# Two-block transformer kernel: the next weight slab is split ahead of a feed-forward's last gated product, and the rotary tables are made after the first feed-forward step

**Profiler page.** The page is one execution under the profiler, slowest core; times in us unless marked ns, Lnnn a source line. Parts: engine busy times, 40 slices in busy tenths (PEclk is TensorE's granted clock), DMA queues, the critical chain, the costliest instruction groups (busy, mean ns, idle before and its releaser), DMA issues.

```text
span 2229.5 us, 33727 instructions
## 1 busy us (share of the span) xinstructions
PE 2152.7 (97%) x13574; PEld 1925.2 (86%) x13574; DVE 1444.5 (65%) x1967; ACT 1002.8 (45%) x1404; POOL 38.7 (2%) x43
## 2 busy tenths in 40 slices
PE   7999999999999989999999999899999999989998
PEld 6888998889888888888888889778888888978887
DVE  6777777777877547674465458965447456667444
ACT  3433554334433455443453446454445434555443
POOL 0000000000000000000000000000000000001000
PEclk9999999999999999999999999999999999999999
DMA  8777445876776331355545543225554553425552
GB/s 339 280 297 290 169 170 197 319 294 231 283 294 252 141 141 55 133 209 187 188 153 188 187 151 114 76 76 208 183 174 170 175 186 129 152 76 172 187 184 80
DMA packets 75610, 417.54 MB, mean 187 GB/s; under 512 B 5888, under 2 KB 6016, under 8 KB 51840
## 3 DMA queue, kind: packets, MB, share of 16 engines
q1 hardware_dynamic: 75520, 416.27, 51.6%
HBM read 415.20 MB, written 1.05 MB: 187 GB/s over the span
## 4 chain that ended last, share of the span: by engine, by line
PE 82%; DVE 12%; ACT 3%; issue 1%; DMA 1%; POOL 0%; SPq 0%; DVEq 0%; ACTq 0%
PE AB L693 13%; PE AB L695 13%; PE AB L694 13%; PE Y L281 8%; PE Y L283 8%; PE Y L282 8%; DVE lo L1900 3%; DVE qT L2639 3%; PE M L640 2%; PE N L736 2%; PE AB L281 2%; PE AB L282 2%; PE AB L283 2%; PE M L583 1%; ACT hi L1392 1%
## 5 line engine op out<-in xcount | busy, mean ns | idle before, releaser
L1900 DVE TENSOR_TENSOR lo<-raw,hi 128x2048 fp32r<-128x2048 f32 x310 | 709.7, 2290 | 481.4 <-ACT hi L1392 481.0
L1392 ACT ACTIVATE hi<-raw 128x2048 fp32r<-128x2048 f32 x322 | 614.0, 1912 | 551.4 <-PE Y L283 264.4
L693 PE MATMUL AB<-hi,h_hi 128*128 128x512 f32 x1280 | 506.4, 396 | 3.3 <-DVE lo L1900 3.3
L695 PE MATMUL AB<-hi,h_lo 128*128 128x512 f32 x1280 | 499.2, 390 | 0.0
L694 PE MATMUL AB<-lo,h_hi 128*128 128x512 f32 x1280 | 499.1, 390 | 0.0
L281 PE MATMUL Y<-g_hi,hi 128*128 128x256 f32 x1304 | 369.5, 283 | 0.0
L283 PE MATMUL Y<-g_hi,lo 128*128 128x256 f32 x1304 | 369.0, 283 | 0.0
L282 PE MATMUL Y<-g_lo,hi 128*128 128x256 f32 x1304 | 369.0, 283 | 0.0
L693 PEld LDWEIGHTS AB<-hi,h_hi 128*128 128x128 f32 x1280 | 240.9, 188 | 51.4 <-DVE lo L1900 3.8
L695 PEld LDWEIGHTS AB<-hi,h_lo 128*128 128x128 f32 x1280 | 240.6, 188 | 50.3
L694 PEld LDWEIGHTS AB<-lo,h_hi 128*128 128x128 f32 x1280 | 241.1, 188 | 47.7
(11 more groups left out here) (408 smaller groups left out, 2960.0 us busy)
## 6 DMA issues: line engine op xcount, KB each, us to landing
raw<-slabs SPq DMA_DIRECT2D x322, 1024.0 KB, 5.0
ada_raw<-ada SPq DMA_DIRECT2D x34, 2048.0 KB, 7.8
ada_raw<-ada SPq DMA_DIRECT2D x2, 1024.0 KB, 14.8
kT<-ada SPq DMA_DIRECT2D x1, 1024.0 KB, 10.1
vt<-ada SPq DMA_DIRECT2D x1, 1024.0 KB, 12.1
x<-x_t SPq DMA_DIRECT2D x1, 1024.0 KB, 14.1
out_t<-x SPq DMA_DIRECT2D x4, 256.0 KB, 2.5
vec<-vectors SPq DMA_DIRECT2D x1, 462.0 KB, 3.6
```

The costliest lines, as they stand in the source:

```text
L693: nc.tensor.matmul(out_, h_hi[:, k, at], w_hi, start=start, stop=False)
L695: return nc.tensor.matmul(out_, h_lo[:, k, at], w_hi, start=False, stop=stop)
L1392: nc.scalar.activation(hi[slot][:, :], raw[slot][:, :], ACT.Copy).then_inc(hi_done[slot], 1)
L1900: nc.vector.tensor_tensor(lo[slot][:, :], raw[slot][:, :], hi[slot][:, :].bitcast(F32), ALU.subtract).then_inc(lo_done[slot], 1)
```

**Old kernel.**

- time, median of 3: 2231.72 us
- profiled execution, its own time: 2231.32 us
- its span: 2229.5 us
- PE busy: 2152.7 us (97%)
- DVE busy: 1444.5 us (65%)
- ACT busy: 1002.8 us (45%)
- POOL busy: 38.7 us (2%)
- `lo` differences, L1900: 310 of 2290 ns
- `hi` roundings, L1392: 322 of 1912 ns
- chain that ended last: PE 82%, DVE 12%, ACT 3%

**Computes.**

```python
# first block, layer l (adaptive gains and gates from c)
h = modulate(x, norm_g[l, 0], sh1, sc1)
x = x + 0.5 * g1[:, None] * swiglu(h, ff_w13[l, 0], ff_w2[l, 0])
h = modulate(x, norm_g[l, 1], sh2, sc2)
x = x + g2[:, None] * mixer(h)              # l=0: convolution + MLA (rotary tables), l=1: NSA
h = modulate(x, norm_g[l, 2], sh3, sc3)
x = x + 0.5 * g3[:, None] * swiglu(h, ff_w13[l, 1], ff_w2[l, 1])
# ... after two layers x = rms_norm(x, final_g)
# second block, layer i (norm before and after each part)
def _half_ffn(x, g_pre, g_post, w_gate, w_up, w_down):
    h = _rmsnorm(x, g_pre)
    f = (jax.nn.silu(h @ w_gate) * (h @ w_up)) @ w_down
    return x + 0.5 * _rmsnorm(f, g_post)
# mixers there: i=0 conformer convolution, i=1 differential attention
```

**Modification.** Three places change. In the feed-forward, ScalarE rounds the next slab between silu and the rounding of the last gated product, and the second next slab after the square-root table is loaded, as before. VectorE takes the first of these differences between the gate product and z_lo, and no longer at the start of `add` behind a feed-forward. In the first feed-forward, ScalarE makes the rotary tables (two Sin instructions, with a table load) after its first step and no longer before it.

```diff
             def ffn(f):        # ScalarE
                 next_slab()
                 next_slab()
                 next_slab()
-                if f == 0:
-                    rope_tables()
...
                 step(1, y_tok[:, :, A], (j0 - 1) % 3, (j0 - 1) // 3 + 1, first=True)
+                if f == 0:
+                    rope_tables()
                 with act.Fori(2, NSTEP - 1) as i:
                     step(i, ab_tok[:, :, A], sb_, i + nb)
                 step(NSTEP - 1, ab_tok[:, :, A], sb_, NSTEP - 1 + nb, a=False)
                 j = c["slab"] - 2
                 next_slab()
                 silu_of(ab_tok[:, :, A], j % 3, j // 3 + 1)
+                n_ahead = min(2, NSLAB - c["slab"])
+                if n_ahead:
+                    next_slab()
                 g_split(g0 + NSTEP - 1, z_hi)
                 if f >= 4:
                     c.take("stat")
                 sqrt_table()
-                ahead()
+                if n_ahead:
+                    next_slab()
+                c["ahead"] = n_ahead
...
             def ffn(f):        # VectorE
                 next_slab()
                 gated(g0 + NSTEP - 1, ab_tok[:, :, B])
+                if c["slab"] < NSLAB:
+                    split(c["slab"] % 3, c["slab"] // 3)
                 gate_lo(g0 + NSTEP - 1, z_hi, z_lo)
...
             def add(n):        # VectorE, behind a feed-forward
                 else:
-                    first_low()
                     gates_()
                     out_of(0)
                     out_of(1)
```

**Forecast.** The prediction took TensorE to bound the kernel nearly everywhere, except at the end of a feed-forward. Its terms, ends and rotary tables, summed as 2231.7 - 4.1 - 2.7 = 2224.9 us, range 2221.5 to 2228.

**After the run.** The edit hardly moved the run time (-0.34%).

The changed kernel takes 2224.03 us (median of 8 runs, 2221.15 to 2233.81) against 2231.72 us in the same session (8 runs, 2229.83 to 2234.38): ratio 0.9966, 95% interval 0.9954 to 0.9978, or 7.7 us less (4.9 to 10.3 by the interval). The profiled execution has a span of 2222.2 us, 7.3 less than before.

The account below looks back on a forecast made before the run.

Parts of the forecast that it names:

- the ends: Feed-forward ends: four before the sandwich-norm block give 0.8 us each, about 1.3 at two with modulation columns; 4.1 us off.
- the first step: First feed-forward's first step: silu and rounding start some 4 us earlier, removing TensorE's whole 2.8 us wait; 2.7 us off.
- The wait: First feed-forward's first step: silu waits for Sin and two table loads; TensorE waits 2.8 us for the slab difference behind it.
- the three later ends: Later feed-forward ends: they wait for ScalarE's own squares of the last bank and give nothing.
- z_lo, now behind the difference, would still be in time: Feed-forward end: z_lo done near 1127.9, TensorE wants it near 1128.5, so no new wait.

**Why the prediction was right, and where it was not.**

The forecast was 2224.9 us, faster, and 2224.03 was measured. The total is right, in part by luck: of its two terms the ends came out right in the trace, the first step was put 1.9 us too small, and losses of about the same size were not forecast.

**Main cause.** Some 4.5 of the 7.7 us come from the first step of the first feed-forward. With the rotary tables moved and nothing else, the kernel took 2227.46 us for 2231.98 (ratio 0.9976, 0.9966 to 0.9985). Before, silu stood behind Sin on ScalarE, the next slab's rounding and difference came behind silu, TensorE waited 2.8 us for that difference and then ran at half clock. The rest is put down to the ends of the first four feed-forwards: from z_hi, the rounding of the last gated product, to the root of the next norm it took 11.77 us at the fourth and takes 10.87.

**The first step was put at 2.7 us, the length of TensorE's wait. That term was mis-sized: it is 4.6 in the trace.** From start to start the hold-up was 3.1 us. Behind it TensorE ran at the lower of its two clock levels, 1.2 instead of 2.4 GHz, from 60.3 to 63.4 us (granted clock 0.57 over 60 to 64 us). Products came every 0.43 us, not every 0.23, and this cost 1.5 us more. The page of the profile with its 40 slices shows nothing of it. With the wait left in place and TensorE kept busy by 12 products of zeros, the granted clock stayed 1.00 and the work behind took 1.5 us less, though the time of that whole kernel, 2231.78 us for 2231.98, did not show it: half clock in its second mixer took 1.6 us back. The Trainium skill, "TensorE: Matmul & The Clock Gate", What's actually happening, says that a hardware block halves the array's clock according to how busy the array has recently been. By that rule a wait can cost more than its length, and this trace agrees, with 1.5 us behind a wait of 2.8.

**The wait was explained by Sin and two table loads ahead of silu. That reading of the rows was not exact.** One of the two loads ran in idle time (47.49 to 48.77 us). ScalarE then sat idle for 4.35 us, until VectorE had the angles for Sin at 53.12; Sin took 0.9 us and the load for silu 1.28, and silu ran at 55.36. In the changed kernel it runs at 51.26, 4.1 us earlier, as forecast.

**The ends were put at 0.8 us each, and 1.3 at the two where modulation columns stand in the last step: some 4.1 in all. In the trace they gave 1.1, 1.1, 0.9 and 0.9, 4.0 in all.** The reasoning held: VectorE had nearly caught up with the banks of Y, so most of the 2.3 us of the difference had been hidden (the last pair of residual sums, counted from z_hi, came only 0.1 us earlier), and only the late chain of squares, pair sums and products with ones was won. That the three later ends give nothing also held: from z_hi to the root it is 10.87 us there in both kernels.

**It was expected that z_lo, now behind the difference, would still be in time.** It was: at the fourth end it ran from 1120.12 to 1120.80, 0.8 us before the first product that takes it (1121.58), and TensorE had no wait for it. Before it was done 1.5 us ahead; the least that is left at any end is 0.5.

**The two moves at the ends were taken as one. They are not.** With VectorE's difference put back to the start of the residual sums and ScalarE's rounding left early, the kernel took 2224.39 us, the same as with both, and from z_hi to the root it was again 10.87 us. What had been late was the rounding, behind z_hi and the load of the square-root table.

**What was given back was not forecast.** In the first mixer the changed kernel met half clock (granted 0.56 and 0.58 over 326 to 330 us), where the kernel before, with as much idle time just ahead, had full clock; this cost 1.5 us, and 0.4 more went in the third mixer. Products of zeros in the short waits of the first mixer brought the clock there back to 1.00. So errors nearly cancelled in the profiled execution: 1.9 too little for the first step, 1.9 of losses left out, and 0.3 of an earlier start and 0.2 in the second mixer that no step of the forecast had; its span is 7.3 us shorter, for a forecast of 6.8.

**How much of the ends' gain is in the measured time stays open.** On top of the moved tables they gave 3.4 us by the medians (2224.03 for 2227.46), but the intervals of the two kernels overlap (0.9954 to 0.9978 and 0.9966 to 0.9985). With the ends changed and the rotary tables left, the kernel took 2232.24 us for 2231.98, nothing gained, though its trace had all four shorter ends; in the profiled execution TensorE at half clock in the second mixer (0.62 over 890 to 898 and 0.61 over 902 to 906 us, against 0.79 and 1.00) took 2.9 us back, and six of its ten executions had a mean clock of 0.990 or less, against 2 of 31. The ends together with 12 filler products in the first step took 2229.45 us, not clear of nothing gained (ratio 0.9978 to 1.0002). In the profiled executions, the half clock that went from the first step came up at a new place in the changed kernel (first mixer), with the tables alone and with the filler products alone (second mixer), and at none with the ends and the filler products together. Why it falls on one place in one kernel and on another in the next was not found.

**What to carry to other kernels.**

Price a wait of TensorE with the granted clock of the windows behind it, not with its length alone: one of 2.8 us cost some 4.6 here. When two engines hand work to each other, look for the first of them that is late: an early rounding on ScalarE gave the whole gain of the ends in the trace, and an early difference on VectorE added nothing to it. A gain of 1 to 4 us that the trace shows at its place can be missing from the time of a 2.2 ms kernel, since stretches at half clock that cost 1.3 to 3 us come and go elsewhere; compare the trace at the place as well as the whole.

**What the runs showed of the hardware.**

Half-idle TensorE is a risk, not a certainty, of half clock. In the first mixer 2.0 of 4 us busy was followed by a clock of 0.56 in the changed kernel (322 to 328 us) and of 1.00 in the kernel before (328 to 334 us), with the same instructions. The Trainium skill, "TensorE: Matmul & The Clock Gate", What's actually happening, says that the block's timing runs freely and does not restart with a kernel; whether that explains these places no run here shows.

One table load disappeared with the order. Before, Sin came ahead of silu and each had its load. Timeline of ScalarE in the kernel before:

```profile
47.49 1.28 ACT L1437 ACT_TABLE_LOAD   x1
...
54.07 1.28 ACT L1484 ACT_TABLE_LOAD   x1
```

In the changed kernel silu comes first, and Sin runs behind it without a load:

```profile
47.08 1.28 ACT L1482 ACT_TABLE_LOAD   x1
51.26 0.60 ACT L1482 ACTIVATE silu<-Y 128x512 f32<-128x512 f32 x1 [2.90 <-PE Y L695]
...
59.57 0.50 ACT L1437 ACTIVATE ot<-qT,small 32x256 f32<-32x256 f32 x1
```

So the table that was loaded for silu also served Sin, while the load for Sin was followed by a second one for silu; whether that second one was needed no run here shows. The Trainium skill, "ScalarE: Activation LUTs", Table sets: the hidden batching unit, says that tables come in sets of several functions and that calls should be grouped by set; here the order of two functions decided between one load and two, 1.28 us each.
